# Loading gate weights one chunk at a time until pairs of slots have long been free

### What is the reference?

```python
xn = rmsnorm(x, norm1_g)
q, k, v, r, a_lr, cb, cc, ch, cu, cv = split(xn @ w_in)
mix = concat([gla(q, k, v, a_lr) * silu(r), cb * conv(cc * ch), gelu(cu) * chunk_mlp(cv)])
x = x + mix @ w_out
xn = rmsnorm(x, norm2_g)
x = x + (silu(xn @ w_gate) * (xn @ w_up)) @ w_down     # 2048 -> 5632 -> 2048
y = rmsnorm(x, final_g)
```

### What was edited?

From chunk 120 on, a pair of slots is taken only if both of its slots were released at least so many chunks ago; the distance is 26 less one chunk for every seven since chunk 120. Otherwise the chunk is loaded singly, 4 KB a partition out of the paired layout of the weights, into the slot that was released first, the 5 slots outside the pairs among them. A pair still begins at an even chunk. With the new choice the last single chunk is chunk 169. The order of the chunks and all of the work of the other engines stay. `w_in` is also split into two tensors in memory, and `w_out` goes through the new helper; with `UNIT = 1` both keep their layout.

```diff
+LEAD, DROP = 26, 7
+
+def choices(r, free):
+    c = r - XCH
+    slots = [i for i, _ in free if c <= SHARED_LAST or i not in SHARED]
+    if c < PAIRED:
+        return [(i,) for i in slots]
+
+    last_use = {i: after[1] if after[0] == "lo" else 0 for i, after in free}
+    pairs = [p for p in PAIRS if r % 2 == 0 and p[0] in slots and p[1] in slots]
+    early = [p for p in pairs if max(last_use[i] for i in p) <= r + 1 - LEAD + (c - PAIRED) // DROP]
+    return early or [(i,) for i in slots]
...
-        if r - XCH >= PAIRED:
-            if r % 2 == 0:
-                ready = {slot: (i, after) for i, (slot, after) in enumerate(free)}
-                pairs = [p for p in PAIRS if p[0] in ready and p[1] in ready and (r - XCH < SHARED_LAST or p[0] not in SHARED)]
-                pair = min(pairs, key=lambda p: max(ready[q][0] for q in p))
...
+        ready = {slot: i for i, (slot, _) in enumerate(free)}
+        group = min(choices(r, free), key=lambda g: max(ready[q] for q in g))
+        afters = [free[ready[q]][1] for q in group]
+        free = [f for f in free if f[0] not in group]
+        uses[group[0]] += 1
+        for i, slot in enumerate(group):
+            slots.append((slot, group[0], uses[group[0]], afters if i == 0 else None, len(group)))
+            free.append((slot, ("lo", r + i + 1)))
...
+        def weights(c, n):
+
+            for name, first, unit in (("w_down", FIRST["down0"], 2), ("w_gu", FIRST["gate0"], 2), ("w_out", FIRST["out0"], UNIT),
+                                      ("w_r", FIRST["r1"], UNIT), ("w_in", 0, 1)):
+                if c >= first:
+                    at = (c - first) % unit * CK * W
+                    return t[name][(c - first) // unit][:, at:at + n * CK * W]
...
-                if r - XCH >= PAIRED:
-                    if r % 2 == 0:
...
-                        sp.dma_start(raw_pair(r), src).then_inc(come, 16)
...
+                elif slots[r][3] is not None:
+                    sp.dma_start(raw_group(r), weights(c, slots[r][4])).then_inc(come, 16)
```

More of the change, by code:

```diff
@@ L79 @@
 SHARED_LAST = FIRST["gate0"] + 23
-PAIRS = ((0, 1), (2, 3), *[(ROOM_SLOT[i], ROOM_SLOT[i + 1]) for i in range(0, ROOM, 2)],
-         *[(i, i + 1) for i in range(RAW + ROOM, SINGLE_E, 2)])
+UNIT = 1
 PAIRED = FIRST["gate0"]
+PAIRS = [(0, 1), (2, 3), *[(ROOM_SLOT[i], ROOM_SLOT[i + 1]) for i in range(0, ROOM, 2)],
+         *[(i, i + 1) for i in range(RAW + ROOM, SINGLE_E, 2)]]
+LEAD, DROP = 26, 7
[8 more added lines that the diff above has]
+    return early or [(i,) for i in slots]
 def raw_slots():
@@ L100, in raw_slots @@
     uses, slots = [0] * (RAW + len(comes)), []
-    for r in range(XCH + NCH):
-        if r - XCH >= PAIRED:
-            if r % 2 == 0:
-                ready = {slot: (i, after) for i, (slot, after) in enumerate(free)}
-                pairs = [p for p in PAIRS if p[0] in ready and p[1] in ready and (r - XCH < SHARED_LAST or p[0] not in SHARED)]
-                pair = min(pairs, key=lambda p: max(ready[q][0] for q in p))
[L107 to L120, removed]
+    while len(slots) < XCH + NCH:
+        r = len(slots)
+        c = r - XCH
+        ready = {slot: i for i, (slot, _) in enumerate(free)}
[6 more added lines that the diff above has]
+            free.append((slot, ("lo", r + i + 1)))
+            for j, (kind, what, chunk) in enumerate(comes):
+                if c + i == chunk + 2:
+                    free.append((RAW + j, (kind, what)))
     return slots
@@ L284, in raw_slot @@
         def raw_slot(r):
-            slot, use, _ = slots[r]
-            if r - XCH >= PAIRED and slot < RAW:
+            slot, holder, use, _, _ = slots[r]
+            if slot < 4 and r - XCH >= PAIRED:
                 at = slot // 2 * 2 * CK * TX + slot % 2 * CK * W
-                return raw[:].rearrange("p i f -> p (i f)")[:, at:at + CK * W], raw_in[slot // 2 * 2], 16 * use
-            places = [raw[:, i, :] for i in range(RAW)] + [room[:, (i + 3) % ROOM, :] for i in range(ROOM)]
-            places += [E[:, E_M + i * CK * W:E_M + (i + 1) * CK * W] for i in range(MORE)]
@@ L292, in raw_slot @@
[L292 to L301, removed]
+                place = raw[:].rearrange("p i f -> p (i f)")[:, at:at + CK * W]
+            else:
+                places = [raw[:, i, :] for i in range(RAW)] + [room[:, (i + 3) % ROOM, :] for i in range(ROOM)]
+                places += [E[:, E_M + i * CK * W:E_M + (i + 1) * CK * W] for i in range(MORE)]
+                places += [partner_room[:, i, :] for i in range(LAST)]
+                places += [late[:, i, :] for i in range(ROOM)]
+                places += [E[:, E_KT + i * CK * W:E_KT + (i + 1) * CK * W] for i in range(2)]
+                places += [E[:, E_U:E_U + CK * W], gates_room[:], mixing_room[:]]
+                place = places[slot]
@@ L302, in raw_pair, with raw_group @@
+            return place, raw_in[holder], 16 * use
+        def raw_group(r):
+            slot, _, _, _, n = slots[r]
+            if n == 1:
+                return raw_slot(r)[0][:, 0:CK * W]
             if slot < RAW:
-                return raw[:].rearrange("p i f -> p (i f)")[:, slot * CK * TX:slot * CK * TX + 2 * CK * W]
+                return raw[:].rearrange("p i f -> p (i f)")[:, slot * CK * TX:slot * CK * TX + n * CK * W]
             if slot < RAW + ROOM:
                 at = ROOM_SLOT.index(slot)
-                return room[:, at:at + 2, :].rearrange("p i f -> p (i f)")
+                return room[:, at:at + n, :].rearrange("p i f -> p (i f)")
@@ L312, in raw_pair @@
                 return partner_room[:].rearrange("p i f -> p (i f)")
-            return late[:, slot - LATE:slot - LATE + 2, :].rearrange("p i f -> p (i f)")
+            return late[:, slot - LATE:slot - LATE + n, :].rearrange("p i f -> p (i f)")
+        def weights(c, n):
[4 more added lines that the diff above has]
+                    return t[name][(c - first) // unit][:, at:at + n * CK * W]
         def acc(name):
@@ L342, in _ @@
             for r in range(XCH + NCH):
-                for kind, n in [after for after in slots[r][2] or () if after]:
+                for kind, n in [after for after in slots[r][3] or () if after]:
                     if kind == "lo":
@@ L353, in _ @@
                 slot, come, _ = raw_slot(r)
-                if r - XCH >= PAIRED:
-                    if r % 2 == 0:
-                        c = r - XCH
-                        src = t["w_gu"][(c - FIRST["gate0"]) // 2] if c < FIRST["down0"] else t["w_down"][(c - FIRST["down0"]) // 2]
-                        sp.dma_start(raw_pair(r), src).then_inc(come, 16)
-                    continue
+                c = r // 2 if r < 2 * XCH else r - XCH
                 if r < 2 * HALVED:
-                    c = r // 2
                     if r % 2 == 0:
@@ L367, in _ @@
                                 .then_inc(w_come, 16)
[L368 to L377, removed]
+                elif r < 2 * XCH and r % 2 == 0:
+                    sp.dma_start(slot, t["x_t"][c]).then_inc(come, 16)
+                elif slots[r][3] is not None:
+                    sp.dma_start(raw_group(r), weights(c, slots[r][4])).then_inc(come, 16)
             for done, cols in (("y_scaled_v", slice(2 * W, D)), ("y_scaled_a", slice(0, 2 * W))):
@@ L1642, with together @@
     wgu = np.stack([a["w_gate"][0].reshape(D, GU, W), a["w_up"][0].reshape(D, GU, W)], axis=2).reshape(D, 2 * DFF)
-    wgu, wdown = [x.reshape(-1, 2, P, CK * W).transpose(0, 2, 1, 3).reshape(-1, P, 2 * CK * W)
-                  for x in (chunks(wgu), chunks(a["w_down"][0]))]
-    wgu, wdown = np.ascontiguousarray(wgu), np.ascontiguousarray(wdown)
+    def together(x, unit):
+        return np.ascontiguousarray(x.reshape(-1, unit, P, CK * W).transpose(0, 2, 1, 3).reshape(-1, P, unit * CK * W))
+    wgu, wdown = together(chunks(wgu), 2), together(chunks(a["w_down"][0]), 2)
     ws, bs = a["cm_ws"][0], a["cm_bs"][0]
@@ L1686 @@
             "x_tiles": xp[order].reshape(NT, P, KT, P).transpose(1, 2, 0, 3),
-            "w_in": chunks(win), "w_out": chunks(wo), "w_gu": wgu, "w_down": wdown,
+            "w_in": chunks(win)[:FIRST["r1"]], "w_r": together(chunks(win)[FIRST["r1"]:], UNIT), "w_out": together(chunks(wo), UNIT), "w_gu": wgu, "w_down": wdown,
             "vecs": vecs, "wal": cols["alr"].reshape(KT, P, RANK).transpose(1, 0, 2).reshape(P, -1),
```

### Where does the old version spend its time?

The page is one execution under the profiler, slowest core; times in us unless marked ns, Lnnn a source line. Parts: engine busy times, 40 slices in busy tenths (PEclk is TensorE's granted clock), DMA queues, the critical chain, the costliest instruction groups (busy, mean ns, idle before and its releaser), DMA issues.

```text
span 703.3 us, 9054 instructions; the slowest of 8 cores (695.8 to 703.3 us)
## 1 busy us (share of the span) xinstructions
PE 669.7 (95%) x3323; PEld 433.2 (62%) x3323; DVE 566.3 (81%) x622; ACT 496.9 (71%) x603; POOL 34.1 (5%) x43
## 2 busy tenths in 40 slices
PE   8999989999999999999999999999899999899995
PEld 7988656788786556656656666555455555455552
DVE  5665887987788699989989999787787878777884
ACT  6554778776857878897778777666676666666674
POOL 0132800000100000000000000000000000000000
PEclk9999999999999999999999999999999999999998
DMA  8999589998899999999999999999999999999971
GB/s 217 241 316 269 180 276 293 282 308 263 256 323 332 321 334 297 332 337 337 329 338 335 336 335 333 338 339 325 338 335 339 340 333 337 340 334 339 330 263 34
DMA packets 40259, 214.27 MB, mean 305 GB/s; under 512 B 4991, under 2 KB 5012, under 8 KB 22862
## 3 DMA queue, kind: packets, MB, share of 16 engines
q1 hardware_dynamic: 38176, 206.11, 89.5%
q0 software_dynamic: 1888, 7.53, 4.0%
q10 hardware_dynamic: 152, 0.06, 0.0%
HBM read 212.52 MB, written 1.16 MB: 304 GB/s over the span
## 4 chain that ended last, share of the span: by engine, by line
PE 38%; DMA 38%; DVE 13%; ACT 7%; issue 3%; SPq 0%; DVEq 0%; ACTq 0%
DMA raw_partner<-w_down_in 14%; DMA early<-w_gu_in 14%; PE bank L456 11%; PE bank L458 11%; PE bank L457 11%; DVE w_lo L1596 9%; DMA raw<-w_in_in 6%; ACT w_hi L1127 4%; DMA early<-w_down_in 3%; ACT L761 1%; DVE log_terms L1279 1%; PE bank L527 1%; PE bank L528 1%; DVE early L1274 1%; DVE early L1286 0%
## 5 line engine op out<-in xcount | busy, mean ns | idle before, releaser
L1596 DVE TENSOR_TENSOR w_lo<-raw,w_hi 128x1024 fp32r<-128x1024 f32 x106 | 128.4, 1229 | 41.7 <-ACT w_hi L1127 39.5
L456 PE MATMUL bank<-w_hi,hn 128*68 128x512 f32 x352 | 140.2, 398 | 7.0 <-DVE w_lo L1596 5.9
L1127 ACT CAST w_hi<-raw 128x1024 fp32r<-128x1024 f32 x106 | 109.0, 1047 | 53.0 <-PE bank L458 16.1
L457 PE MATMUL bank<-w_hi,hn 128*68 128x512 f32 x352 | 138.4, 393 | 0.0
L458 PE MATMUL bank<-w_lo,hn 128*68 128x512 f32 x352 | 138.3, 393 | 0.0
L1596 DVE TENSOR_TENSOR w_lo<-raw_room,w_hi 128x1024 fp32r<-128x1024 f32 x83 | 99.4, 1222 | 21.9 <-ACT w_hi L1127 19.9
L1127 ACT CAST w_hi<-raw_room 128x1024 fp32r<-128x1024 f32 x83 | 85.4, 1050 | 33.7 <-PE bank L458 13.4
L1596 DVE TENSOR_TENSOR w_lo<-early,w_hi 128x1024 fp32r<-128x1024 f32 x74 | 88.4, 1223 | 16.3 <-ACT w_hi L1127 13.7
L1596 DVE TENSOR_TENSOR w_lo<-raw_late,w_hi 128x1024 fp32r<-128x1024 f32 x71 | 84.9, 1223 | 16.3 <-ACT w_hi L1127 14.1
L1127 ACT CAST w_hi<-early 128x1024 fp32r<-128x1024 f32 x74 | 75.6, 1048 | 28.9 <-PE bank L458 11.9
L1127 ACT CAST w_hi<-raw_late 128x1024 fp32r<-128x1024 f32 x71 | 72.8, 1050 | 28.7 <-DMA raw_late<-w_down_in 9.7
(11 more groups left out here) (254 smaller groups left out, 1018.3 us busy)
## 6 DMA issues: line engine op xcount, KB each, us to landing
raw<-w_in_in SPq DMA_DIRECT2D x45, 512.0 KB, 8.0
raw_late<-w_gu_in SPq DMA_DIRECT2D x21, 1024.0 KB, 17.1
raw_room<-w_gu_in SPq DMA_DIRECT2D x20, 1024.0 KB, 16.8
early<-w_gu_in SPq DMA_DIRECT2D x19, 1024.0 KB, 17.9
raw<-w_gu_in SPq DMA_DIRECT2D x19, 1024.0 KB, 18.7
raw_room<-w_down_in SPq DMA_DIRECT2D x10, 1024.0 KB, 24.7
early<-w_down_in SPq DMA_DIRECT2D x10, 1024.0 KB, 25.0
raw_late<-w_down_in SPq DMA_DIRECT2D x10, 1024.0 KB, 24.5
```

The costliest lines, as they stand in the source:

```text
L456: pe.matmul(out, op_h, mv_h, start=first, stop=False)
L457: pe.matmul(out, op_l, mv_h, start=False, stop=False)
L1127: nc.scalar.copy(w_hi[:, c % RING, :, :].rearrange("p k f -> p (k f)"), w[:, 0:CK * W])\
L1596: v.tensor_tensor(w_lo[:, c % RING, :, :].rearrange("p k f -> p (k f)"), w[:, 0:CK * W], f32(w_hi[:, c % RING, :, :].rearrange("p k f -> p ...
```

### What were the times without the change?

| what | before |
|---|---|
| time, median of 3 runs | 712.27 us (699.16 to 736.81) |
| profiled execution: its time | 705.43 us |
| profiled execution: span of the slowest core | 703.3 us |
| TensorE busy | 669.7 us (95%) |
| VectorE busy | 566.3 us (81%) |
| ScalarE busy | 496.9 us (71%) |
| moved by DMA | 214.27 MB, mean 305 GB/s |
| chain that ended last | PE 38%, DMA 38%, DVE 13%, ACT 7% |

### Did it help?

The edit cost 2.1% of the run time.

The changed kernel took 714.51 us (median of 6 runs, 714.28 to 733.47), the kernel before 712.0 us (median of 6, 699.16 to 736.81). The ratio given for the comparison is 1.0207, with a 95% interval of 1.0182 to 1.0231; it sets the four executions of the changed kernel near 714.4 us against the two of the kernel before that ended at 699.16 and 700.68 us. The medians differ by only 2.5 us, since the kernel before also took 711.75 to 712.27 us in three executions. The clock of each core is not on record for these six executions of the kernel before. That the two short ones ran at the full clock is inferred: no execution on record with a core at a low clock took less than 708 us.

A forecast was written before the change was run, and what follows sets the result against it. The prediction took the weight stream to bound the kernel from its middle on; 2.0 us won less up to 1.2 us gave about 1 to 2 us off some 703 us: 701.5 us, range 694 to 712.

The forecast's parts named there:

- the change is worth what it alters in the bytes moved: From mid-kernel on the weight stream bounds the kernel, at 334 GB/s from 400 to 500 us; the tail stays.
- a run of some 703 us: Whole kernel before: the base time from which the forecast took about 1 to 2 us off.
- The gap in the issues: Where gate blocks begin to load, 265 to 285 us: single chunks remove a drained queue, winning 0.67 MB or 2.0 us.
- Single chunks are slower by up to 1.2 us: Up to chunk 169: at most 49 transfers of 512 KB, 25.7 MB, at 329 against 334 GB/s, cost up to 1.2 us.
- The bytes are won for the later stretch.: TensorE is busy throughout the gap, so the 2.0 us of bytes pay off only later, where it waits.
- The rival named in the prediction: Later pairs wait again for their second slot: five 2 us gaps, about 713 us; no chance of its own given.

### Why was the prediction wrong?

**The main cause.** The prediction gave 701.5 us with a range of 694 to 712; 714.51 us was measured. The cause is TensorE's granted clock, not the loads. In the profiled execution of the changed kernel six cores ran at 0.81 of the full clock from about 12 to 172 us and ended at 707.0 to 712.5 us, while the two that kept 1.00 ended at 696.4 and 696.7 us. When both kernels were later run side by side on one chip, nearly all cores of both met the low clock, and the ratio was 1.0017 (0.9999 to 1.0034): of the 2.5 us between the medians of the first measurement (714.51 and 712.0 us) 0.9 us were left, within the noise. With zeros for the weights of the input projection no core of either kernel met it: the kernel before took 697.01 us and the changed kernel 698.90 us, while the kernel before without zeros took 712.16 us on that chip.

**The step that failed.** The prediction held that "the change is worth what it alters in the bytes moved", and set that off against "a run of some 703 us". This base is what missed. It took the one profiled execution, where all eight cores were at 0.994 or more, for the usual one; and 703 us is the span of that execution, whose time was 705.43 us. The times of before were 699.16, 712.27 and 736.81 us, and two of the three lay above the profiled execution; that spread was a sign that the profile itself did not give. In the later runs none of 56 executions of the kernel before had all cores at full clock, and the medians of its groups were 711.5 to 712.6 us; the changed kernel, run beside it, took 712.41 us. Whether the change altered the chance of the low clock in the first measurement is not shown: there the kernel before ended below 706 us in three of seven executions and the changed kernel in none of six.

**The gap in the issues.** Predicted: the pause of 12.6 us between two issues lets the queue drain, and single chunks remove it. This held in part. The pause became 8.7 us with four single transfers ahead of it, and it still ends when the same pair of slots as before comes free. Both slots of that pair come free late, after chunks 98 and 100, not one of them as the prediction read it. With zeros for the input weights the mean rate from 265 to 285 us over eight cores rose from 282 to 309 GB/s. Predicted for the whole: 0.67 MB or 2.0 us; shown with zeros: 0.40 MB or 1.2 us from 250 to 300 us. The size was too large, at least in part because some of the dip comes at a DMA share of 0.97 (247 GB/s from 270 to 275 us on a core of the changed kernel at full clock), where the engines do not lack transfers.

**Single chunks are slower by up to 1.2 us.** This counted all 49 chunks up to the last single one; the new choice loads only 14 singly (122 to 125, 144 to 149 and 166 to 169), 7.3 MB, so by the same rates (329 and 334 GB/s) the term is at most 0.3 us. No run measured it by itself.

**"The bytes are won for the later stretch."** This step failed too: the prediction took 2 us of bytes moved ahead as 2 us off the end. At an equal clock the changed kernel is not ahead: 694.2 against 693.3 us (means of 40 core spans, both kernels with zeros for the input weights), and within 0.4% when both are mostly at the low clock. The bytes were won and kept until 660 us (336.1 against 335.1 GB/s from 200 to 660 us, in the mean of eight cores of one profile each), but the end did not follow them. TensorE waited more from 440 to 500 us (1.4 against 0.6 us idle) and less from 500 to 600 us (4.2 against 4.5 us), and the stream ran out more slowly, at 241 against 299 GB/s from 670 to 675 us; what slowed it stays open. In the two kernels with zeros the median time from issue to landing of a gate or up pair was 13.4 to 14.8 us with the old choice, over the four groups of slots that the page lists, and 17.3 to 21.1 us with the new one. The new choice also uses the slots outside the pairs (four in the kernel's list, not five), and so issues further ahead: the load of chunk 174 waits for `w_lo` of chunk 155 instead of 157. A likely reading is that more transfers share the stream and the chunk needed next is complete later; that was argued from these rows, and no run isolated it.

**The rival named in the prediction**, five new gaps of 2 us from broken pairs, did not appear: the rate from 400 to 500 us is 337 GB/s on a core at full clock in the changed kernel, and 339 GB/s in the mean of eight cores in both kernels with zeros.

### What carries over to other kernels?

Before explaining a difference of 2%, set the granted clock of each core beside its span, in every execution of both kernels: a difference that follows the clock and lies in a stretch ahead of the change is not the change's, unless the change alters how often the clock falls. A spread of times wider than the effect that is forecast says that one profile shows one case only, and the forecast should be made for each. Here 0.40 MB more moved by 300 us did not bring the end forward: a gain in bytes counts only when the stage that ends last finds its next input sooner, so look at the waits of that stage and at how the stream runs out, and not only at the rate.

### What did the runs show of the hardware?

The clock fell quickly. Core 2 of the changed kernel from 10 us on (length; busy time and count of PE, PEld, DVE, ACT, POOL; granted clock, DMA share, GB/s):

```profile
10.00:11.00 1.00, 0.91 (x7) 0.91 (x8) 0.10 (x2) 1.00 (x3) 0.00 (x0) 1.00 0.83 249
11.00:12.00 1.00, 1.00 (x10) 1.00 (x9) 1.00 (x2) 1.00 (x2) 0.00 (x0) 0.94 0.97 319
12.00:13.00 1.00, 1.00 (x10) 1.00 (x9) 0.96 (x2) 0.53 (x2) 0.00 (x0) 0.81 0.90 294
```

TensorE was multiplying nearly without a break from 7 us on; core 0 did the same and stayed at 1.00, which is the 2.4 GHz level, while 0.81 is neither that nor the 1.2 GHz level. The clock rose again near 172 us, with TensorE busy throughout and the same kinds of matmul on either side; one with 512 columns lasted 433 to 438 ns from 100 to 172 us and 392 to 396 ns from 172 to 200 us. What ended the low clock was not found. What the matmuls hold matters: with zeros for the weights of the input projection none of 80 core spans showed a low clock. The Trainium skill, in "TensorE: Matmul & The Clock Gate", under "Seeing it yourself", tells of a peak-current limit that takes a whole die to 13/16 of the clock (81.2%) and that operands of all zeros do not trip. The level and the effect of zeros agree with these runs (0.81, and 0.994 or more on every core with zeros). The reach does not: in the profiled execution of the changed kernel cores 0 and 1 kept 0.998 while cores 2 and 3 of the same die had 0.954 and 0.955. In all 110 executions of these kernels whose clocks are on record, the two cores of each pair (0 and 1, 2 and 3, 4 and 5, 6 and 7) were at the same level, both full or both low, and which pairs fell changed from one execution to the next. Why some pairs stay at the full clock was not found.
